# The dense stages of a hybrid decoder step as one lane over groups of 416 tokens

## The diff under test

The stages `mix_out`, `mem_attention`, `ffn_in` and `ffn_out` are replaced by one lane, `feed_lanes`, that takes 416 tokens at a time through all of them. Activations stand transposed (channels on partitions); the residual stream and the feed-forward activations stay in SBUF. Every weight is loaded in blocks of 128 output columns through a ring of four buffers, anew for each of the five groups. The lane has two PSUM banks. Its norms add the squares of eight blocks on GpSimd and sum across partitions with a matmul against ones; SiLU is made of Exp and Ln. The sample tokens' output projection, which the sample's memory attention needs first, is a small stage `mix_sample`. The recurrences get three PSUM banks each, single input buffers, shared scratch tiles, a ring of two masks for the triangular inverse, and one more slot (`Ak`) in RWKV. Lower clamps go from -80 to -43. The lane runs alone, after the recurrences.

```diff
...
-def mix_out(nc, pr, x_rows, g_mem, hT):
...
+def mix_sample(nc, pr, x_sample, g_mem, hT):
...
+    def __init__(self, masks, eye, X, XT, Y, AM):
+        self.masks, self.eye, self.X, self.XT, self.Y, self.AM = masks, eye, X, XT, Y, AM
...
-        return pool.tensor_tensor(self.AM[:, b, :, :], at, mid(self.masks[:, b, :], 6), ALU.mult)
+        return pool.tensor_tensor(self.AM[b % 2], at, mid(self.masks[:, b, :], 6), ALU.mult)
...
-def rwkv_lanes(nc, st, pr, S, C):
+def rwkv_lanes(nc, st, pr, S, C, first, count):
...
+    plan = ["pre", "proj", "mid"] + ["idle"] * C.idle + ["flip", "A", "Ak", "RV"] + names_x + names_j + ["post", "back"]
+    L.slots = len(plan) * count
...
-    stored = [st.sem(f"r_stored{j}") for j in range(2)]
+    oT = st.sb("r_oT", [P, 3, P])
+    inv = Scan64(C.levels, C.eye, six(rs), six(Dx), six(kp), (six(G_), six(ep)))
+    B = [st.ps(f"r_b{j}", [P, 512]) for j in range(3)]
+    loaded, stored = st.sem("r_loaded"), st.sem("r_stored")
...
+                if slot == "Ak" and t + 1 < count:
+                    need(sp, T, "fv", t)
+                    need(sp, V, "R", t)
+                    load(t + 1)
...
+                    for b in range(2):
                         inv.pool(pool, APb[:, :, 0, :], b).then_inc(Gp.sem, 1)
-
+                    need(pool, V, "xt0", t)
+                    inv.pool(pool, APb[:, :, 0, :], 2).then_inc(Gp.sem, 1)
+                if slot in ("W1", "W2", "W3"):
+                    need(pool, T, "Y" + slot[1], t)
+                    inv.pool(pool, APb[:, :, 0, :], int(slot[1]) + 2).then_inc(Gp.sem, 1)
...
+def feed_lanes(nc, st, pr, C):
+    L = Lanes()
+    G, NA, RING = CH, 9, 4
+    PARTS = (range(0, 8), range(8, 15), range(15, 22))
+    SUB = [(0, 104), (104, 104), (208, 104), (312, 104)]
+    LAST = [(0, 104), (104, 104), (208, 104), (312, 72), (384, NS)]
+    sub = lambda c: SUB if c < NCH - 1 else LAST
+
+    plan = [("op", m) for m in range(8)] + [("gap", 0), ("ns", 0)] + [("wq", j) for j in range(4)] + [("gap", 1)]
+    for i in range(4):
+        plan += [("sc", i), ("gap", 2), ("nrm", i), ("tp", i), ("gap", 4), ("pv", i)]
+    plan += [("gap", 5)] + [("wo", m) for m in range(8)] + [("gap", 6), ("ns", 1)]
+    for f in range(FB):
+        plan += [("fg", f), ("fv", f)]
+        if f in (8, 15):
+            plan += [("fo", m + (f > 8) * 8) for m in range(8)]
+    plan += [("gap", 7), ("gap", 8)] + [("fo", m) for m in range(16, 24)] + [("gap", 9), ("ns", 2), ("gap", 10)]
+    plan += [("ft", i) for i in range(5)] + [("gap", 11)]
...
+    h = st.sb("f_h", [P, KD, G])
+    xT = st.sb("f_xT", [P, KD, G])
+    W = st.sb("f_W", [P, RING, KD, P])
...
+    B = [st.ps(f"f_b{j}", [P, 512]) for j in range(2)]
...
+    FREED = dict(op="opk", ns="nsk", wq="qk", sc="expk", tp="ptk", pv="pvk", wo="wok", fg="gk", fv="vk", fo="fok", ft="ftk")
+    weighted = [u for u in units if u[0] in ("op", "wq", "wo", "fg", "fv", "fo")]
+    w_number = {u: n for n, u in enumerate(weighted)}
+    bank = lambda u: B[number[u] % 2]
...
+        def weights(upto):
+            nonlocal nxt
+            while nxt < min(upto, len(weighted)):
+                u = weighted[nxt]
+                if nxt >= RING:
+                    E.wait(sp, *weighted[nxt - RING])
+                src, n = source(u)
+                sp.dma_start(W[:, nxt % RING, 0:n, :], src).then_inc(w_in[nxt % RING], 16)
+                nxt += 1
...
+    def free(pe, u):
+        n = number[u]
+        if n >= 2:
+            kind, c, j = units[n - 2]
+            E.wait(pe, FREED[kind], c, j)
+
+    def ready(pe, u):
+        n = w_number[u]
+        pe.wait_ge(w_in[n % RING], 16 * (n // RING + 1))
+        return W[:, n % RING, :, :]
+
+    def pe_lane(pe):
+        def step(c, kind, j):
+            u = (kind, c, j)
+            if kind in ("op", "wq", "fg", "fv"):
+                w = ready(pe, u)
+                free(pe, u)
+                if kind == "op" and j == 0:
+                    pe.wait_ge(o_in, 16 * (c + 1))
+                for k in range(KD):
+                    if kind == "wq" and j == 0:
+                        E.wait(pe, "h", c, k)
+                    if kind == "fg" and j == 0:
+                        E.wait(pe, "h", c, 8 + k)
+                    mm = pe.matmul(bank(u)[:, 0:G], w[:, k, :], h[:, k, :], start=(k == 0), stop=(k == KD - 1 and kind != "op"))
+                if kind == "op":
+                    n = c * 8 + j
+                    pe.wait_ge(x_in[n % 2], 16 * (n // 2 + 1 + (2 * (j // 2 + 1) if c == NCH - 1 else 0)))
+                    for i, (at, m) in enumerate(sub(c)):
+                        mm = pe.matmul(bank(u)[:, at:at + m], xs[0:m, n % 2, i, :], pr.ident[0:m, 0:m],
+                                       start=False, stop=(i == len(sub(c)) - 1))
+                mm.then_inc(E.sem[kind], 1)
+            if kind == "ns":
+                if j == 2:
+                    E.wait(pe, "fok", c, 23)
+                E.wait(pe, "add", c, 7 * j + 6)
+                free(pe, u)
+                pe.matmul(bank(u)[:, 0:G], pr.ones[:, :], acc, start=True, stop=True).then_inc(E.sem[kind], 1)
+            if kind == "sc":
+                at, n = sub(c)[j]
+                E.wait(pe, "qk", c, 3)
+                for x in range(2):
+                    u = (kind, c, 2 * j + x)
+                    free(pe, u)
+                    for hh in (2 * x, 2 * x + 1):
+                        mm = pe.matmul(bank(u)[0:n, (hh % 2) * MEM:(hh % 2 + 1) * MEM], qT[:, hh, at:at + n], C.mK_T[:, hh, :],
+                                       start=True, stop=True)
+                    mm.then_inc(E.sem[kind], 1)
+            if kind == "tp":
+                at, n = sub(c)[j]
+                E.wait(pe, "nrm", c, j)
+                for x in range(2):
+                    u = (kind, c, 2 * j + x)
+                    free(pe, u)
+                    for hh in range(MH):
+                        mm = pe.transpose(bank(u)[:, hh * 104:hh * 104 + n], prob[0:n, hh, x * P:(x + 1) * P], pr.ident[0:n, 0:n])
+                    mm.then_inc(E.sem[kind], 1)
+            if kind == "pv":
+                at, n = sub(c)[j]
+                E.wait(pe, "ptk", c, 2 * j + 1)
+                free(pe, u)
+                for hh in range(MH):
+                    for x in range(2):
+                        mm = pe.matmul(bank(u)[:, hh * 104:hh * 104 + n], C.mV[:, x, hh * MHD:(hh + 1) * MHD], pT[:, x, hh, 0:n],
+                                       start=(x == 0), stop=(x == 1))
+                mm.then_inc(E.sem[kind], 1)
+            if kind == "wo":
+                w = ready(pe, u)
+                free(pe, u)
+                E.wait(pe, "pvk", c, 3)
+                if c == NCH - 1:
+                    pe.wait_ge(samp, 1)
+                for k in range(MH):
+                    mm = pe.matmul(bank(u)[:, 0:G], w[:, k, :], qT[:, k, :], start=(k == 0), stop=(k == MH - 1))
+                mm.then_inc(E.sem[kind], 1)
+            if kind == "fo":
+                part = PARTS[j // 8]
+                w = ready(pe, u)
+                free(pe, u)
+                for k, f in enumerate(part):
+                    if j % 8 == 0:
+                        E.wait(pe, "act", c, f)
+                    mm = pe.matmul(bank(u)[:, 0:G], w[:, k, :], a[:, f % NA, :], start=(k == 0), stop=(k == len(part) - 1))
+                mm.then_inc(E.sem[kind], 1)
+            if kind == "ft" and j < len(sub(c)):
+                at, n = sub(c)[j]
+                for x in range(2):
+                    u = (kind, c, 2 * j + x)
+                    free(pe, u)
+                    if j == 0:
+                        E.wait(pe, "yT", c, 4 * x + 3)
+                    for k in range(4):
+                        mm = pe.transpose(bank(u)[0:n, k * P:(k + 1) * P], xT[:, 4 * x + k, at:at + n], pr.ident[:, :])
+                    mm.then_inc(E.sem[kind], 1)
...
+        def square(c, w, m):
+            n = 8 * w + m
+            if m == 0:
+                if w or c:
+                    E.wait(act, "ns", c, w - 1)
+                act.activation(acc, xT[:, m, :], ACT.Square).then_inc(E.sem["sq"], 1)
+                return
+            if m > 2:
+                E.wait(act, "add", c, 7 * w + m - 3)
+            act.activation(sq[:, m % 2, :], xT[:, m, :], ACT.Square).then_inc(E.sem["sq"], 1)
+
+        def step(c, kind, j):
+            u = (kind, c, j)
+            if kind == "op":
+                E.wait(act, "op", c, j)
+                act.activation(xT[:, j, :], bank(u)[:, 0:G], ACT.Copy).then_inc(E.sem["opk"], 1)
+                E.wait(act, "opk", c, j)
+                square(c, 0, j)
+            if kind == "ns":
+                E.wait(act, "ns", c, j)
+                act.activation(rstd[:, :], bank(u)[:, 0:G], ACT.Ln, scale=1.0 / D, bias=pr.eps[:, :]).then_inc(E.sem["nsk"], 1)
+                E.wait(act, "nsk", c, j)
+                act.activation(rstd[:, :], rstd[:, :], ACT.Exp, scale=-0.5).then_inc(E.sem["rstd"], 1)
...
```

(180 more changed lines are left out.)

1096 lines of the change are left out of this document (463 added, 633 removed).

## What the kernel has to compute

```python
    cols = rmsnorm(x, p['norm_mix']) @ p['w_in']
    o_a, gdn_buf, gdn_s = gdn_mixer(a_cols, ...)       # chunked gated delta rule, 6 heads
    o_b = attn_fn(q_b, k_b, v_b, lam)                  # differential attention, 4 heads
    o_c, rw_prev, rw_s = rwkv7_mixer(c_cols, ...)      # RWKV-7 recurrence, 6 heads
    x = x + jnp.concatenate([o_a, o_b, o_c], axis=-1) @ p['w_out']
    x = x + mem_attend(rmsnorm(x, p['norm_mem']), mem_k, mem_v, p['mem_wq'], p['mem_wo'])
    f, ffn_buf = conv_ffn(rmsnorm(x, p['norm_ffn']), ffn_buf, p['ffn_w_in'], p['ffn_conv_w'],
                          p['ffn_conv_b'], p['ffn_w_out'])
    x = x + f                                          # then a final rmsnorm
def mem_attend(h, mem_k, mem_v, wq, wo):   # 4 heads of 128, 256 memory rows
    q = (h @ wq).reshape(bsz, t, MEM_HEADS, MEM_HD)
    s = jnp.einsum('bthd,bmhd->bhtm', q.astype(F32), mem_k.astype(F32)) * (MEM_HD ** -0.5)
    p = jax.nn.softmax(s, axis=-1)
    o = jnp.einsum('bhtm,bmhd->bthd', p, mem_v.astype(F32)).reshape(bsz, t, MEM_INNER)
    return o.astype(h.dtype) @ wo
def conv_ffn(h, buf, w_in, conv_w, conv_b, w_out):   # D_FF = 2816, conv of width 3 over tokens
    gate, val = jnp.split(h @ w_in, 2, axis=-1)
    gate, new_buf = causal_dwconv(gate, buf, conv_w, conv_b)
    return (jax.nn.silu(gate) * val) @ w_out, new_buf
```

## Baseline

| | before |
|---|---|
| median of 3 runs | 6808.88 us (6797.8 to 6814.84) |
| profiled execution | 6806.66 us, span 6805.0 us |
| PE / PEld / DVE / ACT / POOL busy | 5452.0 / 3383.8 / 2110.3 / 1420.9 / 740.3 us |
| mean granted TensorE clock | 0.857 of full speed |
| DMA | 398.55 MB, mean 59 GB/s |
| busy PE in 40 slices of 170 us, tenths | 6989899956544766776775597777899999978999 |

### One profiled run, no edit

How to read it: one execution, slowest core, us unless ns; L and a number is a source line. 1 busy time by engine, 2 the same in 40 slices (tenths; PEclk the granted TensorE clock), 3 DMA queues, 4 the chain that set the end, 5 groups by cost and what they waited for, 6 DMA issues and landing times. The chain is left out here.

```text
span 6805.0 us, 91064 instructions
## 1 busy us (share of the span) xinstructions
PE 5452.0 (80%) x34878; PEld 3383.8 (50%) x34878; DVE 2110.3 (31%) x4533; ACT 1420.9 (21%) x3128; POOL 740.3 (11%) x1084
## 2 busy tenths in 40 slices
PE   6989899956544766776775597777899999978999
PEld 4544455533323655665664243766455555543443
DVE  1156655422213555555554411022111111110000
ACT  2245443311111222222211011122111111110111
POOL 0012211124441111111111000000000000000000
PEclk9989999967776767776676598699899999989999
DMA  2110111057751000000000122211111111113221
GB/s 79 46 32 32 35 33 35 33 159 227 229 172 41 24 24 24 22 15 24 24 15 18 49 94 75 105 37 37 40 38 37 37 37 37 37 54 111 61 70 39
DMA packets 398482, 398.55 MB, mean 59 GB/s; under 512 B 74719, under 2 KB 349663, under 8 KB 395268
## 3 DMA queue, kind: packets, MB, share of 16 engines
q1 hardware_dynamic: 359142, 305.23, 15.2%
q0 software_dynamic: 24576, 67.14, 3.4%
q10 hardware_dynamic: 14400, 21.31, 0.8%
HBM read 304.01 MB, written 89.56 MB: 58 GB/s over the span
## 5 line engine op out<-in xcount | busy, mean ns | idle before, releaser
L1133 PE MATMUL s_acc<-s_hT,s_W 128*128 128x416 f32 x3520 | 1231.9, 513 | 6.5 <-DMA s_W<-in_ffn_w_in_dram 6.5
L1133 PEld LDWEIGHTS s_acc<-s_hT,s_W 128*128 128x128 f32 x3520 | 669.9, 190 | 568.0 <-issue 561.3
L1241 PE MATMUL s_y<-s_w,s_a 128*128 128x512 f32 (+1 forms) x1496 | 644.7, 594 | 47.1 <-DMA s_x<-x 47.1
L522 PE MATMUL s_p_acc<-s_hT,s_p_W 128*128 128x416 f32 x1600 | 624.8, 537 | 9.0 <-DMA s_p_W<-in_w_in_dram 9.0
L1241 PEld LDWEIGHTS s_y<-s_w,s_a 128*128 128x128 f32 (+1 forms) x1496 | 278.0, 186 | 413.3 <-issue 413.3
L522 PEld LDWEIGHTS s_p_acc<-s_hT,s_p_W 128*128 128x128 f32 x1600 | 298.6, 195 | 286.7 <-issue 267.7
L1739 POOL DMA_DIRECT2D s_V<-in_cache_diff_v_dram x512 | 274.8, 537 | 401.1 <-issue 396.9
L1180 DVE TENSOR_SCALAR s_mix<-s_raw_s,s_f_taps 128x32 f32<-128x32 f32 x22 | 5.3, 242 | 1001.5 <-ACT s_raw_s L1157 1001.5
L800 PE MATMUL s_y<-s_w_out,s_oT 128*128 128x512 f32 (+1 forms) x544 | 240.3, 600 | 61.4 <-DMA s_x<-in_x_prompt_dram 37.2
L1509 ACT ACTIVATE s_prob<-s_s_ps,s_ntop 128x512 f32<-128x512 f32 (+3 forms) x320 | 196.7, 620 | 368.2 <-DVE s_ntop L1560 368.1
L1763 PE MATMUL s_tp<-s_ident,s_K 128*128 128x128 f32 x1024 | 171.3, 324 | 114.6 <-DMA s_K<-in_cache_diff_k_dram 112.7
(11 more groups left out here) (668 smaller groups left out, 8355.5 us busy)
## 6 DMA issues: line engine op xcount, KB each, us to landing
s_K<-in_cache_diff_k_dram SPq DMA_DIRECT2D x512, 128.0 KB, 2.9
s_V<-in_cache_diff_v_dram POOLq DMA_DIRECT2D x512, 128.0 KB, 3.0
act_t<-s_out SPq DMA_DIRECT2D x22, 1040.0 KB, 5.2
s_W<-in_ffn_w_in_dram SPq DMA_DIRECT2D x44, 512.0 KB, 6.4
s_a<-act_t SPq DMA_DIRECT2D x16, 1408.0 KB, 7.8
cols_t<-s_p_out ACTq DMA_DIRECT2D x100, 208.0 KB, 1.9
s_x<-in_x_prompt_dram SPq DMA_DIRECT2D x32, 512.0 KB, 5.7
x<-s_x SPq DMA_DIRECT2D x32, 512.0 KB, 3.0
```

What stands on the lines that cost most here:

```text
L522: mm = pe.matmul(self.acc[n % 2][:, 0:CH], self.W[:, u, k, :], self.hT[:, k, c * CH:(c + 1) * CH], start=(k == 0), stop=(k == KD - 1))
L1133: mm = pe.matmul(acc[j % 5][:, 0:CH], W[:, u, j % 2, k, :], hT[:, k, c * CH:(c + 1) * CH], start=(k == 0), stop=(k == KD - 1))
L1241: mm = pe.matmul(y[u][c][0:n, :], a[:, u, k, 0:n], w[:, k, c * 512:(c + 1) * 512], start=(k == 0), stop=(k == FB - 1))
```

## Expected

The prediction took TensorE as the bound where the change acts. Its terms, -105 + 75 + 60 + 60 + 50 + 20 = +160, less some 35 us, gave +125 us: 6935 us, range 6840 to 7050.

## Measured

New time over old: 1.0158, so slower.

The median after the change is 6916.01 us, the ratio to before 1.0158 (95% interval 1.0127 to 1.0189): the kernel is slower by 107 us. Its three launches took 6913.24, 6916.01 and 14574.14 us, the last at a granted clock of 0.563 where the others had 0.851, and the ratio leaves that one out. The profiled execution took 6913.24 us, with a span of 6911.5 us.

A forecast was written before the change was run, and what follows sets the result against it.

The forecast's parts named there:

- The work on TensorE stays, the output product gets a little cheaper: Dense stages: the lane keeps TensorE's work, neither smaller nor faster as a whole; feed-forward output product about 616 us, from 644.7.
- The waits at the stages' ends, 105 us, go: Dense stages: about 45 us of waiting for the output weight and some 60 us in the mixing stage are removed.
- Loading every weight five times stays hidden: Lane's weight loads: 512 KB per 5.6 us, about 94 GB/s, under the 293 GB/s seen, so no added time.
- Norms cost 15 times about 5 us, the final transposition 5 times about 12 us: Lane, per group of 416: three norms, 75 us in all; final transposition and store paced by two banks, 60 us.
- Memory attention costs 60 us net, because it loses the overlap of tiles: Lane's attention: 20 sub-tiles in sequence, about 12 us each, where a pipelined form kept TensorE 78% busy; net +60 us.
- The clock falls in the gaps: Lane's attention: the clock falls while TensorE waits between dependent steps; counted within attention's net 60 us, without its own size.
- The sample's own projection costs 50 us: Separate projection of the sample tokens: adds about 50 us, including its weight load.
- Three banks in the recurrences cost 20 us: Recurrences: with three banks, new reuse waits add about 20 us; TensorE is busy 68% at clock 0.69.
- Savings: Dense stages: cheaper output products and the dropped norm flips together take off some 35 us.
- The way to the other side that the prediction named: Masks no longer made in one GpSimd burst: recurrences 100 us or more shorter, stalls halved, about 6760 us; faster 0.09.

## Review

### Why the prediction was right, and where a step of it was not

The prediction was 6935 us, slower by about 126 us; measured were 6916.01 us, slower by 107 us. The main cause lies in the dense part of the kernel (output projection, memory attention, feed-forward part): the lane gives TensorE 80 us more work there and shortens its idle time by only some 22 us. From the first transfer of the output projection to the end it took 2731.7 us before (without the kept memory stages) and 2789.7 us after, +58 us. A separate projection of the sample tokens adds 36 us, the part up to the end of the recurrences 11 us.

TensorE is busy in the dense part for 2494.4 us in the four stages before and for 2574.5 us in the lane. The idle time shrinks so little because the lane stands alone: the waits for loads at the stages' ends are gone, but three norms per group, each a chain of dependent steps, now stop TensorE for about 80 us in all, where it waited 7.7 us for the norms before. With the norms' statistics left out the kernel took 6832.01 us, 84 us less. The longer work is the residual, now added on TensorE (about 44 us), the three products of attention (147.0 us in place of 109.3 us), and the final transposition with the sums of the norms (about 56 us, where the token flips of the norms before took 33 us); a cheaper output product of the feed-forward part gives back 28 us. No run took the residual or the transposition out, so their price is read from the traces alone.

With the lane's attention reordered (double buffers and four banks with it), the same kernel took 6776.8 us, 139 us less, and less than the kernel before. Of all that was tried this won back the most, but the waits in attention are not what the change added: TensorE's idle time in front of the products of attention and the output product behind them was 86.7 us before and is 90.2 us after.

- *The work on TensorE stays, the output product gets a little cheaper.* Right for the products with weights: the output product went from 644.7 to 617.0 us, and the feed-forward part runs at 371.6 us busy of 371.6. Not right for the dense work as a whole, which the prediction let stay as it was: TensorE's busy time rose by 80 us.
- *The waits at the stages' ends, 105 us, go.* Right: in the trace before, 60.2 us of idle time stood in front of the output projection, 47.1 us in front of the output product of the feed-forward part and 15.0 us in front of the query product. The lane has 16.8 us of its own, in which the first group's input is loaded.
- *Loading every weight five times stays hidden.* Right: the output product has 0.0 us of idle time in front of it, and the kernel whose attention was reordered moved the same weights in 139 us less.
- *Norms cost 15 times about 5 us, the final transposition 5 times about 12 us.* The first two norms of a group take 5.4 us each, the last 8.0 us until the first transposition, 94 us in all in place of 75; the transposition takes 10.4 us, 52 us in place of 60. Together 146 where 135 stood.
- *Memory attention costs 60 us net, because it loses the overlap of tiles.* This step failed, though its size is near. The form before had no such overlap to lose: its flip waited 3.03 us for the probabilities in each tile and its value product ran at 3.52 us, where the lane's wait is 3.56 us and its value product 3.63 us. The 78% busy that the prediction read from the stretch held the query and output products between the waits. What the lane adds is four sub-tiles more (20 of 104 tokens for 16 of 128, at nearly the same time each): the three products of attention and the idle time in front of them and of the output product take 237 us (147.0 busy, 90.2 idle) where they took 196 us (109.3 and 86.7), +41 us. The query and output products around it took about 249 us in place of 240 us, +9 us; in the lane they run at clock 0.91 and 0.89, 24.9 and 25.3 us a group, where 22.5 us were seen at clock 1.00. Together that is about +50 us where 60 stood.
- *The clock falls in the gaps.* Right; the prediction gave it no price of its own. After the change the granted clock is 0.76 in attention, a mean of the two levels 1.2 and 2.4 GHz. With the 3.5 us gaps filled with products that nobody reads, it is 1.00 in the same group, the value product falls from 3.63 to 2.03 us, and the whole kernel takes 6872.86 us, 43 us less. As the kernel before had the slow value product too (3.52 us), this is a cost that the lane kept, and not all of it is new. The Trainium skill's page "TensorE: Matmul & The Clock Gate", section "HAM oscillation — how this bites in real kernels", tells of a kernel whose waits between bursts of matmuls make each burst start at the low clock; the trace agrees, with 3.63 us behind the wait and 1.93 us without one.
- *The sample's own projection costs 50 us.* Mis-sized: 36 us by the first transfers, and 47 us more in the kernel where it ran twice (37.7 us in its trace).
- *Three banks in the recurrences cost 20 us.* Near: with the recurrences put back as they were, the kernel took 6899.65 us, 16 us less, but not clear of the noise. The traces show 1565.3 us before and 1581.0 us after for 16 tiles, and 1573.6 us with the old form put back.
- *Left out of the sum*: the residual, added on TensorE through the identity matrix, put at nothing; it took 35.6 us for 272 of its 336 instructions, about 44 us for all. Savings were undercounted as well, which hid it: the token flips of both norms before cost 33 us (16.6 us each), beside the 28 us of the output product, where 35 us stood for both.

So the sum came out near with one wrong reason in it (attention), one missing term (the residual, 44 us) and savings counted too low (61 us where 35 stood), which set each other off. That the total lies within 19 us of the measured time is in part luck. The way to the other side that the prediction named, shorter recurrences by the spread of the masks, did not appear in any run.

### What to carry to other kernels

When stages are fused into a lane, list each wait that the fused order puts on the bounding engine per group, and multiply by the groups; list as well the work that this engine takes over. Here 15 norms brought about 80 us of waits, which ate most of what the boundaries had cost, and the work that TensorE took over made the lane slower. A stage called pipelined should be read from the timeline of one tile before it is credited with hiding anything. Where scores of later sub-tiles can be computed ahead, do it: two buffers, four banks and another order were worth 139 us here, while four banks alone gave 10 us, within the noise. Part of such a wait can be paid a second time: behind 3.5 us of waiting the value product took 3.63 us, and 1.93 us without the wait.

### What was not expected of the hardware

Unused products made the kernel faster: 80 of 416 columns (four for each of 20 sub-tiles, computed while TensorE waits for the probabilities and read by nobody) took 43 us off. In one group's attention TensorE was busy for 30.40 us with them and 27.93 us without, only 2.5 us more, as the clock of what follows them rose. In the attention of the changed kernel, waits of 3.5 us between bursts of some 6.5 us of work kept the clock's mean at 0.76 in the second group; with waits of at most 0.8 us it stayed at 1.00 there and in the two groups after it, and was 0.91 in the first.
